# Cross-attention's score and attend products in three float32r passes instead of one fp32 product

### What is the reference?

```python
def memory_cross_attn(h, mem_n, w_q, w_kv, w_o):
    bsz, t, _ = h.shape
    m = mem_n.shape[1]
    q = (h @ w_q).reshape(bsz, t, XA_HEADS, XA_DH)
    k, v = jnp.split(mem_n @ w_kv, 2, axis=-1)
    k = k.reshape(bsz, m, XA_HEADS, XA_DH)
    v = v.reshape(bsz, m, XA_HEADS, XA_DH)
    s = jnp.einsum('bthd,bmhd->bhtm', q, k).astype(jnp.float32) * (XA_DH ** -0.5)
    p = jax.nn.softmax(s, axis=-1).astype(v.dtype)
    o = jnp.einsum('bhtm,bmhd->bthd', p, v).reshape(bsz, t, D_MODEL)
    return o @ w_o
```

### Which lines change?

K, Q, V and the transposed probabilities are each kept as two float32r parts. ScalarE writes the high part, VectorE subtracts it from the PSUM bank to get the low part and then hands the bank back. Each score and attend product becomes three float32r matmuls through `three`. The low parts lie in buffers whose content is dead at that time (for example the low part of Q in `vx_hi`). ScalarE's list gets eight more 512-column copies per layer (four of Q, four of the probabilities); VectorE's gets eight more subtractions per layer (K and V), and its eight copies of Q and the probabilities become subtractions. The diff, cut to its core:

```diff
--- before.py
+++ after.py
@@ -122,7 +122,7 @@
 T_USES += [("x", 4, 0, 0), ("x", 4, 0, 1)]
 N_T = len(T_USES)
 assert N_T % 2 == 0
-SPLIT_USES = [u for u in T_USES if u[0] in ("x", "h", "mix", "mem")]
+SPLIT_USES = [u for u in T_USES if u[0] in ("x", "h", "mix", "mem", "p")]
 N_TS = len(SPLIT_USES)
 
 
@@ -227,17 +227,21 @@
         av = [gqk[:, n, :] for n in range(2)]
 
         with ExitStack() as region:
-            qT = sb("qT", [P, KD, TOK], F32, region)
-            vx = sb("vx", [P, TT, D], F32, region)
-            p_t = sb("p_t", [P, TT, D], F32, region)
+            qT_hi = sb("qT_hi", [P, KD, TOK], F32R, region)
+            vx_hi = sb("vx_hi", [P, TT, D], F32R, region)
+            p_t_hi = sb("p_t_hi", [P, TT, D], F32R, region)
             mT_hi = sb("mT_hi", [P, KD, TOK], F32R, region)
             mT_lo = sb("mT_lo", [P, KD, TOK], F32R, region)
-            kT = sb("kT", [P, KD, TOK], F32, region)
+            kT_hi = sb("kT_hi", [P, KD, TOK], F32R, region)
             pr = sb("pr", [P, XH, TT, TOK], F32, region)
 
         mem_t = yg
-        pT = [p_t[:, h // 2, h % 2 * COL:(h % 2 + 1) * COL].rearrange("p (m i) -> p m i", m=TT)
-              for h in range(XH)]
+        pT_hi = [p_t_hi[:, h // 2, h % 2 * COL:(h % 2 + 1) * COL].rearrange("p (m i) -> p m i", m=TT)
+                 for h in range(XH)]
+        pT_lo = [qT_hi[:, 2 * h:2 * h + 2, :] for h in range(XH)]
+        vx_lo = [tile.rearrange("p (m k) i -> p m (k i)", m=TT) for tile in (xT_lo[:, 4:8, :], kT_hi[:, 0:4, :])]
+        kT_lo = [p_t_hi[:, w, :].rearrange("p (k i) -> p k i", k=4) for w in range(2)]
+        qT_lo = [vx_hi[:, h % 2, h // 2 * COL:(h // 2 + 1) * COL] for h in range(XH)]
 
         with ExitStack() as region:
             pos_i = sb("pos_i", [P, TT], I32, region)
@@ -309,6 +313,9 @@
         s_rinv = sem("row_sum_inverted")
         s_p = sem("probs_ready")
         s_ohi = sem("attention_hi_copied")
+        s_khi = sem("key_hi_copied")
+        s_qhi = sem("query_hi_copied")
+        s_vhi = sem("value_hi_copied")
 
 
         def half_no(l, ci, h):
@@ -760,10 +767,14 @@
                 bk = h % 2
                 use = "s0" if h < 2 else "s1"
                 wait_m(l, use, bk)
+                lo, k0 = h // 2, 2 * (h % 2)
                 for t in range(TT):
+                    tok = slice(t * P, (t + 1) * P)
                     for kk in range(2):
-                        mm = pe.matmul(mb[bk][:, t * TOK:(t + 1) * TOK], qT[:, 2 * h + kk, t * P:(t + 1) * P],
-                                       kT[:, 2 * h + kk, :], start=kk == 0, stop=kk == 1)
+                        tok_lo = slice(kk * TOK + t * P, kk * TOK + (t + 1) * P)
+                        mm = three(mb[bk][:, t * TOK:(t + 1) * TOK], qT_hi[:, 2 * h + kk, tok],
+                                   qT_lo[h][:, tok_lo], kT_hi[:, 2 * h + kk, :], kT_lo[lo][:, k0 + kk, :],
+                                   kk == 0, kk == 1)
                 mm.then_inc(s_m[bk], 1)
 
             def prob_transposes(l, h):
@@ -777,9 +788,11 @@
                 wait_split(("p", h), l)
                 for dv in range(2):
                     c = h * 256 + dv * P
+                    c_lo = h % 2 * 256 + dv * P
                     for m in range(2):
-                        mm = pe.matmul(acc[q % 2][t][:, dv * TOK:(dv + 1) * TOK], vx[:, m, c:c + P],
-                                       pT[h][:, m, :], start=m == 0, stop=m == 1)
+                        mm = three(acc[q % 2][t][:, dv * TOK:(dv + 1) * TOK], vx_hi[:, m, c:c + P],
+                                   vx_lo[h // 2][:, m, c_lo:c_lo + P], pT_hi[h][:, m, :], pT_lo[h][:, m, :],
+                                   m == 0, m == 1)
                 mm.then_inc(s_acc, 1)
 
             pe.wait_ge(s_first, 32)
@@ -1075,15 +1088,15 @@
                 for t in range(TT):
                     t_hi(l, ("mix", t, g), xT_hi[:, 4 * g:4 * g + 4, t * P:(t + 1) * P])
 
-            def copy_out(l, q, t, dst):
+            def copy_out(l, q, t, dst, done):
                 wait_pass(l, q, t)
-                act.activation(dst, acc[q % 2][t][:, :], ACT.Copy).then_inc(s_accf[bank(q, t)], 1)
+                act.activation(dst, acc[q % 2][t][:, :], ACT.Copy).then_inc(done, 1)
 
             def mix_out(l):
-                copy_out(l, Q_K0, 0, kT[:, 0:2, :])
+                copy_out(l, Q_K0, 0, kT_hi[:, 0:2, :], s_khi)
                 mix_hi(l, 1)
                 split_hi(l, C_OUT + 1, 0)
-                copy_out(l, Q_K0, 1, kT[:, 2:4, :])
+                copy_out(l, Q_K0, 1, kT_hi[:, 2:4, :], s_khi)
                 split_hi(l, C_OUT + 1, 1)
                 y_square(l, 1, Q_OUT, 0, 0)
                 y_square(l, 1, Q_OUT + 1, 1, 0)
@@ -1097,15 +1110,18 @@
                 split_hi(l, C_Q, 0)
 
             def attention(l):
-                copy_out(l, Q_K1, 0, kT[:, 4:6, :])
+                copy_out(l, Q_K1, 0, kT_hi[:, 4:6, :], s_khi)
                 x_hi(l, 2, 0)
                 split_hi(l, C_Q, 1)
                 x_hi(l, 2, 1)
                 x_square(l, 2, 1)
                 split_hi(l, C_Q + 1, 0)
-                copy_out(l, Q_K1, 1, kT[:, 6:8, :])
+                copy_out(l, Q_K1, 1, kT_hi[:, 6:8, :], s_khi)
                 split_hi(l, C_Q + 1, 1)
+                copy_out(l, Q_Q, 0, qT_hi[:, 0:2, :], s_qhi)
                 split_hi(l, C_V, 0)
+                copy_out(l, Q_Q, 1, qT_hi[:, 2:4, :], s_qhi)
+                copy_out(l, Q_Q + 1, 0, qT_hi[:, 4:6, :], s_qhi)
 
                 def exp_scores(h):
 
@@ -1123,16 +1139,24 @@
                 exp_scores(0)
                 exp_scores(1)
                 split_hi(l, C_V, 1)
+                copy_out(l, Q_Q + 1, 1, qT_hi[:, 6:8, :], s_qhi)
                 split_hi(l, C_V + 1, 0)
-                copy_out(l, Q_V, 0, vx[:, 0, 0:COL])
+                copy_out(l, Q_V, 0, vx_hi[:, 0, 0:COL], s_vhi)
                 exp_scores(2)
                 split_hi(l, C_V + 1, 1)
-                copy_out(l, Q_V, 1, vx[:, 1, 0:COL])
+                copy_out(l, Q_V, 1, vx_hi[:, 1, 0:COL], s_vhi)
                 exp_scores(3)
+
+                def p_hi(h):
+                    t_hi(l, ("p", h), pT_hi[h])
+                p_hi(0)
+                p_hi(1)
                 split_hi(l, C_O, 0)
-                copy_out(l, Q_V + 1, 0, vx[:, 0, COL:2 * COL])
+                copy_out(l, Q_V + 1, 0, vx_hi[:, 0, COL:2 * COL], s_vhi)
+                p_hi(2)
                 split_hi(l, C_O, 1)
-                copy_out(l, Q_V + 1, 1, vx[:, 1, COL:2 * COL])
+                copy_out(l, Q_V + 1, 1, vx_hi[:, 1, COL:2 * COL], s_vhi)
+                p_hi(3)
                 for h in range(XH):
                     head_hi(h)
                     if h < 2:
@@ -1442,9 +1466,21 @@
                     s = (slice(None), slice(4 * g, 4 * g + 4), slice(t * P, (t + 1) * P))
                     t_lo(l, ("mix", t, g), xT_lo[s], xT_hi[s])
 
+            def low_part(l, done, n, q, t, dst, hi):
+                dve.wait_ge(done, l * 4 + n + 1)
+                dve.tensor_tensor(dst, acc[q % 2][t][:, :].rearrange("p (k i) -> p k i", k=dst.shape[1]) if
+                                  len(dst.shape) == 3 else acc[q % 2][t][:, :], hi.bitcast(F32),
+                                  ALU.subtract).then_inc(s_accf[bank(q, t)], 1)
+
+            def k_lo(l, c, t):
+                low_part(l, s_khi, 2 * c + t, (Q_K0, Q_K1)[c], t, kT_lo[c][:, 2 * t:2 * t + 2, :],
+                         kT_hi[:, 4 * c + 2 * t:4 * c + 2 * t + 2, :])
+
             def mix_out(l):
+                k_lo(l, 0, 0)
                 mix_lo(l, 1)
                 split_lo(l, C_OUT + 1, 0)
+                k_lo(l, 0, 1)
                 split_lo(l, C_OUT + 1, 1)
                 y_gain(l, 1, Q_OUT, 0, 0)
                 y_gain(l, 1, Q_OUT + 1, 1, 0)
@@ -1458,15 +1494,18 @@
 
             def attention(l):
                 x_lo(l, 2, 0)
+                k_lo(l, 1, 0)
                 split_lo(l, C_Q, 1)
                 x_lo(l, 2, 1)
                 split_lo(l, C_Q + 1, 0)
-
-                def q_copy(c, t):
-                    q = Q_Q + c
-                    dve.wait_ge(s_acc, pass_no(l, q, t) + 1)
-                    dve.tensor_copy(qT[:, 4 * c + 2 * t:4 * c + 2 * t + 2, :].rearrange("p k i -> p (k i)"),
-                                    acc[q % 2][t][:, :]).then_inc(s_accf[bank(q, t)], 1)
+                k_lo(l, 1, 1)
+
+                def q_lo(c, t):
+                    low_part(l, s_qhi, 2 * c + t, Q_Q + c, t, qT_lo[2 * c + t],
+                             qT_hi[:, 4 * c + 2 * t:4 * c + 2 * t + 2, :].rearrange("p k i -> p (k i)"))
+
+                def v_lo(c, t):
+                    low_part(l, s_vhi, 2 * c + t, Q_V + c, t, vx_lo[c][:, t, :], vx_hi[:, t, c * COL:(c + 1) * COL])
 
                 def m_use(h):
                     return m_no(l, "s0" if h < 2 else "s1")
@@ -1491,8 +1530,8 @@
                                                 ALU.mult)
                     ins.then_inc(s_p, 1)
 
```

(24 more changed lines are left out.)

### What did one profiled run look like?

The page is one execution under the profiler, slowest core; times in us unless marked ns, Lnnn a source line. Parts: engine busy times, 40 slices in busy tenths (PEclk is TensorE's granted clock), DMA queues, the critical chain, the costliest instruction groups (busy, mean ns, idle before and its releaser), DMA issues.

```text
span 1216.0 us, 19442 instructions
## 1 busy us (share of the span) xinstructions
PE 1199.8 (99%) x6120; PEld 1009.0 (83%) x6120; DVE 800.2 (66%) x1214; ACT 671.7 (55%) x1117; POOL 160.8 (13%) x282
## 2 busy tenths in 40 slices
PE   7999999999999999999999999999999999999997
PEld 5888888779898888888888888887899988888886
DVE  6776646797656676665476665478866566666655
ACT  6555545656555565553475554377556355555544
POOL 1000001673110100000010000036532001000001
PEclk9999999999999999999999999999999999999999
DMA  8555565453554365555465555554535444555563
GB/s 340 194 186 194 178 209 173 167 190 120 175 174 146 132 205 177 184 205 194 161 210 177 196 197 191 190 202 153 180 119 180 157 147 154 179 195 173 200 209 128
DMA packets 32916, 220.06 MB, mean 181 GB/s; under 512 B 4272, under 2 KB 4528, under 8 KB 8768
## 3 DMA queue, kind: packets, MB, share of 16 engines
q1 hardware_dynamic: 32544, 218.98, 52.9%
q10 hardware_dynamic: 288, 0.02, 0.0%
HBM read 217.93 MB, written 1.05 MB: 180 GB/s over the span
## 4 chain that ended last, share of the span: by engine, by line
PE 95%; DVE 2%; issue 1%; POOL 1%; DMA 0%; ACT 0%; DVEq 0%; ACTq 0%; POOLq 0%
PE acc L470 29%; PE acc L472 29%; PE acc L471 29%; PE tb L531 4%; PE mb L623 1%; PE mb L765 1%; PE acc L781 1%; DVE w_lo L1187 1%; DMA inv_f<-in_inv_freq 0%; PE mb L716 0%; PE mb L700 0%; DVE xT_lo L1193 0%; PE mb L685 0%; PE mb L660 0%; PE mb L471 0%
## 5 line engine op out<-in xcount | busy, mean ns | idle before, releaser
L1187 DVE SCALAR_TENSOR_TENSOR w_lo<-raw,gains,w_hi 128x512 fp32r<-128x512 f32 x580 | 417.3, 781 | 44.7 <-ACT w_hi L874 44.1
L470 PE MATMUL acc<-w_hi,xT_hi 128*128 128x512 f32 x1024 | 406.5, 397 | 3.7 <-DVE w_lo L1575 3.5
L874 ACT ACTIVATE w_hi<-raw,gains 128x512 fp32r<-128x512 f32 x580 | 370.2, 713 | 65.0 <-PE acc L472 64.8
L471 PE MATMUL acc<-w_lo,xT_hi 128*128 128x512 f32 x1024 | 399.9, 390 | 0.0
L472 PE MATMUL acc<-w_hi,xT_lo 128*128 128x512 f32 x1024 | 399.8, 390 | 0.0
L470 PEld LDWEIGHTS acc<-w_hi,xT_hi 128*128 128x128 f32 x1024 | 192.8, 188 | 46.2 <-DVE w_lo L1575 3.9
L472 PEld LDWEIGHTS acc<-w_hi,xT_lo 128*128 128x128 f32 x1024 | 192.8, 188 | 40.8
L471 PEld LDWEIGHTS acc<-w_lo,xT_hi 128*128 128x128 f32 x1024 | 193.0, 188 | 37.8
L1181 DVE TENSOR_TENSOR w_lo<-raw,w_hi 128x1024 fp32r<-128x1024 f32 x112 | 123.9, 1146 | 71.9 <-ACT w_hi L868 70.8
L868 ACT ACTIVATE w_hi<-raw 128x1024 fp32r<-128x1024 f32 x112 | 105.6, 990 | 76.0 <-PE acc L472 76.0
L939 ACT ACTIVATE th<-acc,stats 128x256 f32<-128x256 f32 x88 | 41.8, 475 | 189.1 <-PE acc L472 188.0
(11 more groups left out here) (172 smaller groups left out, 1236.7 us busy)
## 6 DMA issues: line engine op xcount, KB each, us to landing
raw<-in_gu SPq DMA_DIRECT2D x92, 1024.0 KB, 5.1
raw<-in_down SPq DMA_DIRECT2D x32, 1024.0 KB, 5.0
raw<-in_in SPq DMA_DIRECT2D x24, 1024.0 KB, 5.2
raw<-in_kv SPq DMA_DIRECT2D x16, 1024.0 KB, 5.1
raw<-in_down SPq DMA_DIRECT2D x16, 768.0 KB, 4.2
raw<-in_out SPq DMA_DIRECT2D x8, 1024.0 KB, 5.1
raw<-in_q SPq DMA_DIRECT2D x8, 1024.0 KB, 5.2
raw<-in_o SPq DMA_DIRECT2D x8, 1024.0 KB, 5.2
```

Source lines behind the costliest of these rows:

```text
L470: pe.matmul(o, st_hi, mv_hi, start=first, stop=False)
L471: pe.matmul(o, st_hi, mv_lo, start=False, stop=False)
L874: act.activation(w_hi[:, slot, k, :], raw[:, slot, k, :], ACT.Copy, scale=gains[:, ds(g, 1)]).then_inc(s_hi, 1)
L1187: dve.scalar_tensor_tensor(w_lo[:, slot, k, :], raw[:, slot, k, :], gains[:, ds(g, 1)], w_hi[:, slot, k, :].bitcast(F32), ALU.mult, ALU.su ...
```

### How long did it take before?

| what | value |
|---|---|
| median time | 1218.79 us (1218.64 to 1218.84, 3 runs) |
| profiled execution, its time / its span | 1218.08 us / 1216.0 us |
| granted TensorE clock, mean of the span | 0.999 |
| TensorE (PE) busy | 1199.8 us (99%) |
| VectorE (DVE) busy | 800.2 us (66%) |
| ScalarE (ACT) busy | 671.7 us (55%) |
| chain that ended last | PE 95%, DVE 2%; `mb` L765 1%, `acc` L781 1% |

### What was expected?

TensorE, busy 99% of the span, was taken to bound the kernel. Cheaper score and attend products save 2.3 us a layer, 4.6 us in all: 1218.8 - 4.6 = 1214.2 us, likely between 1213.3 and 1216.0.

### Did it help?

About level: a run takes 0.37% less time than it did.

The changed kernel takes 1214.05 us (1213.26 to 1214.32, 7 runs) against 1218.67 us of the kernel before on the same chip (1217.55 to 1218.93, 7 runs). The ratio is 0.9963, with a 95% interval of 0.9951 to 0.9974, so it is 4.6 us faster; the interval allows 3.2 to 6.0 us. The profiled execution took 1213.61 us, with a span of 1211.7 us against 1216.0.

What follows compares the result with a forecast made beforehand.

Steps and rivals of the forecast that it cites:

- The price of a product: Score and attend products on TensorE: 0.43 us each in fp32 becomes 0.36 us in three passes, 2.3 us a layer.
- slow restart behind fp32: TensorE's restart after fp32 score records, claimed to be included in the 0.43 us a product; no separate size given.
- 16 pieces: Eight copies and eight subtractions a layer on the other engines, 0.6 to 0.7 us each, where both have idle time.
- the tightest place: First Q pass: low part ready at 340.63, needed at 341.8; K's new 0.69 us subtraction leaves some 0.5 us.
- The way to a slower kernel: Low parts of K or Q late in both layers; 2.5 us at two places a layer gives 1224 us; slower: 2%.

### Why was the prediction right?

**The main cause of the 4.6 us.** TensorE sets the time, and each of the 64 score and attend products costs it 0.36 us in three float32r passes (on values kept as a part rounded to float32r and the rest) where it cost 0.43 us in fp32. In the trace, the stretch from the first score to the output projection is 2.25 us shorter in layer 0 and 2.23 us in layer 1, 4.48 us in all. With all the new copies and subtractions kept, but fp32 products, the kernel took 1218.35 us against 1218.77 before (ratio 0.9989 to 1.0007): the copies alone change nothing that shows, and the shorter products are the gain.

**The price of a product was right.** The prediction took 0.43 us for fp32 and 3 x 0.12 us for three passes, from the trace of before, and forecast 2.3 us a layer, 4.6 us in all and 1214.2 us; 1214.05 us was measured. With 0.432 us for fp32 the sum is 64 x 0.072 = 4.6 us. The trace shows the products themselves shorter by that much, 0.072 us each, but the whole stretch by 4.48 us; the 0.1 us between them is spread over the other matmuls of the stretch and not explained.

**It scales with the number of products.** With the scores alone in three passes the kernel took 1216.61 us, and with every second product in fp32 it took 1216.09 us, both with an interval of about 1.1 us to each side; half of the gain from 1218.77 would be 1216.5.

**One wording was wrong, though not the number.** The prediction spoke of a slow restart behind fp32 that is part of the 0.43 us: the first float32r pass behind the scores takes 0.31 us to the next instead of 0.12, which looks like a price of 0.19 us. There is none. With fp32 and float32r products in turn, so 16 returns to float32r a layer, a lone fp32 product still cost 0.43 us; at 0.19 us for each return the kernel would have taken about 1221 us. The long gap behind fp32 records belongs to the time of the fp32 product. Counting up to the second pass behind them, as the prediction did, gives the right sum.

**What a pass is made of.** A float32r pass takes 0.120 us over 256 columns and 0.227 us over 512 (17 passes from 369.13 to 372.99 in the trace of the changed kernel), so 0.107 us for 256 columns, which is 2.4 GHz at a granted clock of 1.00, and 0.013 us that do not depend on the width. Four times 0.107 is 0.428, close to the whole fp32 product of 0.432; three times 0.107 is 0.321, and the fixed part brings it to 0.36. Read so, the gain is one pass over 256 columns, 0.107 us, less about 0.035 us of fixed parts. This reading rests on the sums alone; no run took an fp32 product apart. The Trainium skill, on its page "FP8 and Floating Point Precision", section "TensorE Precision Notes", says that true fp32 takes four passes through the array; this trace agrees, with 0.432 us against four times 0.107. The Trainium skill, on its page "TensorE: Matmul & The Clock Gate", section "Back-to-back issue gap", gives N/2.4 + 2.5 ns as the isolated gap of a warm matmul, an estimate of 109 ns for 256 columns and 216 ns for 512, and says that in a stream where each matmul loads its own weights this is too little at small N and too much at large N. Here, where each pass loads its weights (6184 weight loads and 6184 passes in the profile), 256 columns take more, 120 ns, but 512 columns take more too, 227 ns, and the measurement decides. At 109 ns three passes would be 0.33 us, and an estimate from that page's formula would have promised 6.7 us.

**TensorE did not wait, and the slack was small, as forecast.** ScalarE and VectorE got 8 and 9 us more work, a little less than the prediction's 0.6 to 0.7 us for each of 16 pieces, and TensorE's only waits are still those at the start. The prediction named the first Q pass as the tightest place, with some 0.5 us left. Two small errors nearly cancel in that figure: the trace of before has the pass at 341.65 us and not at 341.8, and the new subtraction of K holds VectorE up by 0.60 us and not by 0.69. The trace after shows 0.43 us between the low part and the pass, of which 0.14 us are needed from one to the other. That this margin is real was shown by adding two more VectorE subtractions ahead of it: TensorE then waited in both layers, its pass came 0.90 us late each time, and the kernel took 1216.40 us, half of the gain given back. The way to a slower kernel that the prediction named, late low parts, exists, but needs over 0.3 us more at that place.

### What carries over to other kernels?

- Where TensorE runs without gaps, price a change of its number format by the pace of start to start, per whole product, and count to the second matmul behind the group. The duration of a row and the gap directly behind fp32 mislead.
- Three float32r passes beat one fp32 product at 256 columns by 0.07 us, a sixth of it, and only if the splitting is hidden: look for the one place where an operand arrives less than a copy's time ahead of its use. Here 0.43 us lay between the two, of which 0.3 us were free, and 1.2 us more work made TensorE wait 0.9 us a layer.
- To split a gain into its parts, keep all the helper work and undo only the products; here that one run (1218.35 us against 1218.77) told that the work was free.

### What did the runs show of the hardware?

- At a granted clock of 1.00 a float32r pass takes 120 ns for 256 columns and 227 ns for 512, so about 13 ns beside its columns at both widths. An fp32 record of 256 columns takes 216 ns; if it is two passes, as the sums above suggest, that is only 2 ns more than its columns. So three passes are 0.83 of an fp32 product here (0.36 against 0.432 us), not the 0.75 that counting passes would give.
- Fp32 and float32r matmuls can alternate within one PSUM accumulation at no cost of changing over that shows: 3.15 us for four of each, against 4 x 0.36 + 4 x 0.43 = 3.16.
- With VectorE's low part made late, the first pass behind an idle stretch of 0.75 us took 0.22 us to the next start instead of 0.12, in both layers. That adds 0.1 us to the wait.
- From the end of VectorE's low part (342.93 us) to the start of the TensorE pass that waited for it (343.07 us) 0.14 us went by, in both layers. A gap in the trace smaller than that is no slack.
